# A two-layer decoder trunk: keys turned in pairs, one tile's router logits in column groups, four operations of the first mixer in another order, one piece of expert weights in other buffers

### What is the reference?

```python
x = x + even_mixer(rmsnorm(x, ev_norm), ...)      # layer 0: HGRN2 heads + NSA heads, one output projection
x = x + hier_moe(rmsnorm(x, moe_norm[0]), ...)
x = x + odd_mixer(rmsnorm(x, od_norm), ...)       # layer 1: sliding-window attention, 16 heads, 2 key heads
x = x + hier_moe(rmsnorm(x, moe_norm[1]), ...)

def nsa_mix(...):                                  # 8 query heads, 2 key groups, head size 64
    q = rope_partial(rmsnorm(q, q_gain), pos)
    ks = rope_partial(rmsnorm(ks, k_gain[1]), pos) # selected branch
    kw = rope_partial(rmsnorm(kw, k_gain[2]), pos) # window branch
    ...

def hier_moe(h, w_grp, b_grp, w_exp, b_exp, w_gate, w_up, w_down):
    grp_logits = xt @ w_grp + b_grp                # 4 groups, the best one is taken
    exp_logits = xt @ w_exp + b_exp                # 32 experts, the best 2 of the group
    ...
    hid = silu(xblk @ w_gate[e]) * (xblk @ w_up[e])
    y = hid @ w_down[e]                            # 32 experts, 1024 -> 512 -> 1024
```

### Which lines change?

- The keys are no longer copied twice side by side (`kdup`) before they are turned: two key heads are turned in one 128x128 transpose, and each half of the result is copied out to both halves of `kT`, by ScalarE for the even heads and by VectorE for the odd ones.
- The first tile's logits are computed with the router's weights as the stationary operand and the tokens moving, even and odd k in two column groups, copied out by ScalarE, and added up and turned back by two matmuls. These stand behind the first two steps of the second quarter of the output projection.
- In the first mixer two steps of a value projection go ahead of the compression's second product, `exps(1)` goes behind the square of the recurrence's output, and `scale(0)` is split, its multiplication behind `front(1)`.
- The remaining columns of the first quad's last chunk go into the part of the small-parameter buffer that is no longer read, right behind the last input load of the router. The buffer `TWICE` is then reloaded in plain order.
- The first projection's inputs are scaled in slices of one k, with a signal for each.

```diff
 PARTS = 3
-FIRST_REST = (4, 6, 7, 8, 5, 9, 10)
 LAST_PIECES = ((0, 2048), (2048, 3072), (3072, 3584), (3584, 4096))
...
 SMALL, SMALL_N = columns([
-    ("g0", KD), ("g1", KD), ("g2", KD), ("g3", KD), ("lb", 2 * HG_H), ("hgg", HG_D),
-    ("qg", HD), ("kcg", HD), ("ksg", HD), ("kwg", HD), ("sqg", HD), ("skg", HD),
-    ("pe", 2 * CMP_LEN // 2), ("sink", SW_H), ("rb0", NR), ("rb1", NR),
-    ("rw0", KD * NR), ("rw1", KD * NR), ("w2", 2 * 2 * HD)])
+    ("g0", KD), ("g1", KD), ("g2", KD), ("g3", KD), ("lb", 2 * HG_H),
+    ("sqg", HD), ("skg", HD), ("sink", SW_H), ("rb0", NR), ("rb1", NR), ("rw1", KD * NR),
+    ("w2", 2 * 2 * HD), ("hgg", HG_D), ("qg", HD), ("kcg", HD), ("ksg", HD), ("kwg", HD),
+    ("rw0", KD * NR), ("pe", 2 * CMP_LEN // 2)])
 SMALL_FIRST = SMALL["lb"][1]
...
         rsT, rs_diag = scr[:, 0:S], scr[:, S:2 * S].rearrange("p (a t) -> p a t", a=TT)
-        kdup = scr[:, 0:TT * 4 * 2 * HD].rearrange("p (a k r d) -> p a k r d", a=TT, k=4, r=2)
         lsum = probT[:, 0, :].rearrange("p (h t) -> p h t", h=HG_H)
...
         pickT = scr[:, 5 * S:6 * S]
+        logit_parts = scr[:, 5 * S:5 * S + P]
...
             return TB[:, TABLE["lvl"][0]:TABLE["lvl"][0] + MORE[layer]]
+
+        REST = [CW - HALF - n for n in MORE]
+        assert all(SMALL["w2"][0] + n <= SMALL_N for n in REST)
+
+        def rest(layer):
+
+            return SM[:, SMALL["w2"][0]:SMALL["w2"][0] + REST[layer]]
...
         first_picked = sem("first_picked")
+        parts_done, parts_read = sem("parts_done"), sem("parts_read")
         m_pick, m_pickw_turned, m_pickT = sem("m_pick"), sem("m_pickw_turned"), sem("m_pickT")
...
         xT_part, last_dve, last_act = [sem(f"xT_part{half}") for half in range(2)], sem("last_dve"), sem("last_act")
-        piece_landed, odd_half = [sem(f"piece_landed{f}") for f in range(3)] + [w_landed[TWICE]], sem("odd_half")
+        piece_landed, odd_half = first_landed[0:3] + [w_landed[TWICE]], sem("odd_half")
         stored, down_half_done = sem("stored"), sem("down_half_done")
...
-                def second_half_of_first():
-
-                    sp.wait_ge(chunk_done, done + 6 + QC * at)
-                    sp.dma_start(buffer(TWICE)[:, HALF + MORE[layer]:CW],
-                                 weights[base + QC - 1, :, HALF + MORE[layer]:CW]).then_inc(w_landed[TWICE], 16)
-
                 def last_in_pieces(i):
...
                     again(j, at + 1)
-                second_half_of_first()
-                for j in FIRST_REST:
-                    again(j, at + 1)
+                for j in range(EARLY, QC - 1):
+                    sp.wait_ge(chunk_done, done + QC * at + j + 1)
+                    load(slots[j], row(j, at + 1))
                 sp.wait_ge(route_ready, layer + 1)
...
                 sp.dma_start(more(layer), weights[base + QC - 1, :, HALF:HALF + MORE[layer]]).then_inc(more_landed, 16)
+
+            def rest_of_first(layer, base):
+
+                sp.dma_start(rest(layer), weights[base + QC - 1, :, HALF + MORE[layer]:CW]).then_inc(w_landed[TWICE], 16)
...
                     inputs_half(MOE0)
+                    rest_of_first(0, MOE0)
                     continue
...
                     inputs_half(MOE1)
+                    rest_of_first(1, MOE1)
                     continue
...
                 if slot == TWICE:
-                    pe.wait_ge(w_landed[slot], 32 * i + (16 if j == 5 else 32))
+                    pe.wait_ge(w_landed[slot], 32 * i + (16 if j == 5 and not first else 32))
                 else:
...
                 pe.wait_ge(heads_ready, TT if layer == 0 else G1 + TT)
-                for k in range(ks):
+                k0 = NH if layer == 0 else SW_H
+                for pair in range(ks // 2):
                     for t in range(TT):
-                        mm = pe.transpose(PS[:, kb + k // 2, (k % 2) * S + t * P:(k % 2) * S + (t + 1) * P],
-                                          kdup[:, t, k, :, :].rearrange("p a d -> p (a d)"), ident)
+                        mm = pe.transpose(PS[:, kb, pair * S + t * P:pair * S + (t + 1) * P],
+                                          heads[:, t, k0 + 2 * pair:k0 + 2 * pair + 2, :].rearrange("p a d -> p (a d)"),
+                                          ident)
                 mm.then_inc(k_turned, 1)
...
                     for k in range(KD):
-                        if h == 0 and k % 4 == 0:
-                            pe.wait_ge(gained_dve, k // 4 + 1)
-                            pe.wait_ge(gained_act, k // 4 + 1)
+                        if h == 0:
+                            pe.wait_ge(gained_act if k % 4 >= 2 else gained_dve, k // 4 * 2 + k % 2 + 1)
                         mm = pe.matmul(PS[:, 4 + h // 2, (h % 2) * S:(h % 2 + 1) * S], w[:, h, k, :], xg[:, k, :],
...
+            w_values = cols(landed(7))
+            project(w_values, 4, 0, 512, range(2))
             pe.wait_ge(cmp_parts, 1)
...
-            w_values = cols(landed(7))
-            project(w_values, 4, 0, 512).then_inc(hv_done, 1)
+            project(w_values, 4, 0, 512, range(2, KD)).then_inc(hv_done, 1)
             level(6)
...
-            def out_quarter(layer, n, c, iters):
+            def out_quarter(layer, n, c, iters, ks=range(KD)):
...
                 at = 512 - 256 * (2 - n)
-                for k in range(KD):
+                for k in ks:
                     mm = pe.matmul(PS[:, 7 if n else 5, 0:256], hT[:, k, P:2 * P], w[:, k, at:at + 256],
                                    start=(k == 0), stop=(k == KD - 1))
-                mm.then_inc(chunk_done if n else quarter_done, 1)
+                if KD - 1 in ks:
+                    mm.then_inc(chunk_done if n else quarter_done, 1)
...
-                def logits(t, ks):
+                rw0 = SMALL["rw%d" % layer][0]
+
+                def first_parts(ks):
                     for k in ks:
-                        mm = pe.matmul(PS[:, 4 if t else 6, t * 64:t * 64 + NR], hT1[:, k, :] if t else hT[:, k, 0:P],
-                                       rw[:, k, :], start=(k == 0), stop=(k == KD - 1))
+                        j = 64 * (k % 2)
+                        mm = pe.matmul(PS[j:j + 64, 6, P:2 * P], SM[:, rw0 + k * NR:rw0 + k * NR + 64], hT[:, k, 0:P],
+                                       start=(k < 2), stop=(k >= KD - 2), skip_group_check=True)
+                    return mm
+
+                def first_logits():
+
+                    pe.wait_ge(parts_read, layer + 1)
+                    for j in (0, 64):
+                        mm = pe.matmul(PS[:, 6, 0:NR], logit_parts, ident[:, j:j + NR],
+                                       start=(j == 0), stop=(j == 64), skip_group_check=True)
+                    return mm
+
+                def logits(ks):
+
+                    for k in ks:
+                        mm = pe.matmul(PS[:, 4, 64:64 + NR], hT1[:, k, :], rw[:, k, :],
+                                       start=(k == 0), stop=(k == KD - 1))
                     return mm
...
                 hT_complete(u, 0, 0)
-                logits(0, range(4))
+                first_parts(range(4))
                 hT_complete(u, 0, 1)
-                logits(0, range(4, KD)).then_inc(routed, 1)
+                first_parts(range(4, KD)).then_inc(parts_done, 1)
                 turn_last(u, 0)
-                out_quarter(layer, 1, c, iters)
+                out_quarter(layer, 1, c, iters, range(2))
+                first_logits().then_inc(routed, 1)
+                out_quarter(layer, 1, c, iters, range(2, KD))
                 m = rt[:, 0, :, :]
...
                 hT_complete(u, 1, 0)
-                logits(1, range(4))
+                logits(range(4))
                 turn_last(u, 1)
                 hT_complete(u, 1, 1)
-                logits(1, (4, 5))
+                logits((4, 5))
                 pe.wait_ge(last_hT, layer + 1)
-                logits(1, (6, 7)).then_inc(routed, 1)
+                logits((6, 7)).then_inc(routed, 1)
...
                     pe.transpose(PS[:, b, 2 * P:3 * P], hid[:, e % 2, :], ident).then_inc(m_hid_turned, 1)
-                    w = halves(moe_landed(layer, i, 3 * e + 2))
                     early = first and e == QE - 1
+                    w = None if early else halves(moe_landed(layer, i, 3 * e + 2, first))
                     if early:
...
                             return more(layer)[:, at:at + 256]
+                        if early:
+                            return rest(layer)[:, at - MORE[layer]:at - MORE[layer] + 256]
                         return w[:, q // 2, f, q % 2 * 256:(q % 2 + 1) * 256]
...
                     else:
-                        pe.wait_ge(piece_landed[n], 16 * (layer + 1))
+                        pe.wait_ge(piece_landed[n], 16 * (layer + 2))
                     for j in range(4):
...
                 for k in range(4 * half + 2, 4 * half + 4):
-                    ins = act.activation(xg[:, k, :], xT[:, k, :], ACT.Copy, scale=sm("g0")[:, k:k + 1])
```

(43 more changed lines are left out.)

### What did one profiled run look like?

How to read it: one execution, slowest core, us unless ns; L and a number is a source line. 1 busy time by engine, 2 the same in 40 slices (tenths; PEclk the granted TensorE clock), 3 DMA queues, 4 the chain that set the end, 5 groups by cost and what they waited for, 6 DMA issues and landing times.

```text
span 1128.1 us, 29280 instructions
## 1 busy us (share of the span) xinstructions
PE 855.6 (76%) x13096; PEld 624.6 (55%) x13096; DVE 299.9 (27%) x959; ACT 187.2 (17%) x496; POOL 25.7 (2%) x29
## 2 busy tenths in 40 slices
PE   7999998878565767576759999788575757676666
PEld 6655657656454545454646457666464545454545
DVE  3576735212111101111103865222111111111101
ACT  4333532110000000000103452101100000000000
POOL 1230000000000000000000000000000000000000
PEclk9999999999897979787999999999888888888899
DMA  9964468999999999999999867999999999999997
GB/s 376 430 251 198 187 230 322 427 429 429 433 429 430 430 431 429 432 430 430 429 427 426 325 271 298 408 429 427 430 430 431 430 430 431 430 430 430 431 427 306
DMA packets 34733, 440.93 MB, mean 391 GB/s; under 512 B 3952, under 2 KB 4080, under 8 KB 8048
## 3 DMA queue, kind: packets, MB, share of 16 engines
q1 hardware_dynamic: 34384, 439.89, 92.9%
q10 hardware_dynamic: 288, 0.15, 0.0%
HBM read 438.97 MB, written 1.05 MB: 390 GB/s over the span
## 4 chain that ended last, share of the span: by engine, by line
DMA 53%; PE 34%; DVE 6%; ACT 3%; issue 3%; SPq 1%; DVEq 0%; ACTq 0%
DMA side<-weights 40%; DMA ring<-weights 13%; PE PS L580 9%; PE PS L1033 7%; PE PS L1067 7%; PE PS L757 1%; SPq L357 1%; PE PS L927 1%; PE PS L590 1%; DVE scr L1672 1%; DVE side L1672 1%; DVE side L1918 1%; PE PS L686 1%; PE PS L668 1%; PE PS L784 1%
## 5 line engine op out<-in xcount | busy, mean ns | idle before, releaser
L1033 PE MATMUL PS<-ring,probT 128*32 128x128 f32 x4480 | 149.8, 292 | 60.7 <-DMA ring<-weights 53.6
L1033 PEld LDWEIGHTS PS<-ring,probT 128*32 128x32 f32 x4480 | 132.9, 118 | 75.3 <-DMA ring<-weights 62.8
L1033 PE MATMUL PS<-side,probT 128*32 128x128 f32 x2688 | 105.0, 319 | 65.6 <-DMA side<-weights 62.4
L1033 PEld LDWEIGHTS PS<-side,probT 128*32 128x32 f32 x2688 | 91.1, 129 | 85.9 <-DMA side<-weights 78.6
L580 PE MATMUL PS<-ring,side 128*128 128x512 f32 (+1 forms) x320 | 136.4, 576 | 0.3 <-DVE side L1956 0.3
L1672 DVE TENSOR_TENSOR scr<-scr,PS 128x128 f32<-128x128 f32 x64 | 18.4, 288 | 394.4 <-ACT scr L1570 327.5
L580 PEld LDWEIGHTS PS<-ring,side 128*128 128x128 f32 x320 | 58.7, 190 | 61.0 <-issue 59.8
L2202 DVE COPY probT<-PS 32x256 f32<-32x256 f32 x112 | 47.5, 424 | 166.9 <-PE PS L1067 166.1
L1067 PE MATMUL PS<-side,scr 128*32 128x256 f32 x842 | 70.8, 482 | 24.3 <-DMA side<-weights 19.1
L1067 PE MATMUL PS<-ring,scr 128*32 128x256 f32 x896 | 64.2, 431 | 20.8 <-DMA ring<-weights 11.0
L1576 ACT ACTIVATE probT<-PS 32x256 f32<-32x256 f32 x112 | 41.9, 374 | 226.9 <-PE PS L1067 226.3
(11 more groups left out here) (289 smaller groups left out, 804.1 us busy)
## 6 DMA issues: line engine op xcount, KB each, us to landing
ring<-weights SPq DMA_DIRECT2D x124, 2048.0 KB, 33.9
side<-weights SPq DMA_DIRECT2D x74, 2048.0 KB, 27.1
side<-weights SPq DMA_DIRECT2D x6, 1024.0 KB, 9.6
ring<-weights SPq DMA_DIRECT2D x10, 512.0 KB, 7.2
xn<-weights SPq DMA_DIRECT2D x2, 1024.0 KB, 7.9
ring<-weights SPq DMA_DIRECT2D x2, 1024.0 KB, 8.4
side<-weights SPq DMA_DIRECT2D x5, 256.0 KB, 24.5
xn<-xT_in SPq DMA_DIRECT2D x2, 512.0 KB, 5.5
```

What stands on the lines that cost most here:

```text
L1033: mm = pe.matmul(PS[f * CAP:(f + 1) * CAP, b, up * P:(up + 1) * P], gatherT[:, k, tok], w[:, k, f * P:(f + 1) * P], start=(k == 0), stop=( ...
```

### What were the times without the change?

| | |
|---|---|
| time, median of 3 (lowest, highest) | 1129.77 us (1129.72, 1131.85) |
| profiled execution | 1129.91 us, its span 1128.1 us |
| busy share of PE, PEld, DVE, ACT, POOL | 76%, 55%, 27%, 17%, 2% |
| bytes moved by DMA | 440.93 MB, mean 391 GB/s |
| chain that ended last | DMA 53%, PE 34%, DVE 6%, ACT 3%, issue 3% |
| granted TensorE clock, mean | 0.92 |

### What was predicted before the run?

It took TensorE's chain up to the first freed buffer, then full DMA engines at about 429 GB/s, as the bound. Terms summed to 5.4 us, counted as 5.0 us for overlap with the next wait: 1124.8 us, range 1122.0 to 1127.8.

### What happened to the run time?

Change in run time: -0.51%.

| | before | after |
|---|---|---|
| time, median of 7 (lowest, highest) | 1129.77 us (1128.67, 1131.85) | 1123.74 us (1122.56, 1127.22) |
| ratio, with its 95% interval | | 0.9949 [0.9939, 0.9960] |
| span of the profiled execution | 1128.1 us | 1121.7 us |

The account below looks back on a forecast made before the run.

Parts of the forecast that it names:

- the order of the operations: First mixer, layer 0: reordered operations fill or shorten TensorE's waits; 1.28, 0.76 and 0.4 us, 2.4 us together.
- the moved columns: Load stream: bytes moved from the full stretch into one with idle DMA; 0.9 us in layer 0, 0.6 in layer 1.
- the key transposes: Mixers: half of them go, 0.5 us in layer 0; 0.25 us in layer 1, less 0.1 us for split evacuations.
- the logits: Both routers: first tile's 1.87 us falls to 1.3 us in column groups; 0.25 us counted for each router.
- the slices: Start of the kernel, first projection's inputs scaled by single slices: 0.3 us, an estimate.
- the filled wait: First mixer, layer 0: two value projection steps fill TensorE's idle time for the compression's copy, 1.28 us.
- TensorE's wait on VectorE: First mixer, layer 0: TensorE's wait for VectorE's read of level 8 goes as the scaling moves behind it, 0.76 us.
- the rest: First mixer, layer 0: what else the reordering and the earlier square give, 0.4 us.
- The failed step: Load stream after layer 0's first reload: taken as continuous at about 429 GB/s, so moved columns count 0.9 us there.
- The way to a slower kernel that was named: Routers and first mixer: ScalarE trip delays expert choice about 1 us each, reordering gains cancelled; about 1132 us, slower 0.03.

### Why was the prediction right, and where it was not?

The forecast was 1124.8 us in a range of 1122.0 to 1127.8; the kernel took 1123.74 us (1129.77 before). The direction and the mechanism held: TensorE's chain up to the first reloaded buffer sets when the weight stream becomes continuous, and what is cut there comes off the end. Two terms were forecast too small, the order of the operations (2.4 us, measured 3.1) and the moved columns (1.5 us, measured 2.5 to 3.0). Three were forecast too large, the key transposes, the logits and the slices. These errors partly cancel, so that the total came out as near as 5.0 against 6.0 us is in part luck.

**The main cause** is in two nearly equal parts: the new order of operations in the first mixer lets the first expert free its first buffer 3.1 us earlier, and the columns that are loaded ahead of that instant shorten what follows it. With the order of the first mixer's operations put back alone, the changed kernel took 1126.59 us, 2.9 us more. With the remaining columns put back alone it took 1126.27 us, 2.5 us more, and with those columns moved alone the old kernel took 1126.53 us instead of 1129.56, 3.0 us less.

**The order of the operations** was forecast at 1.28 us for the filled wait, 0.76 us for TensorE's wait on VectorE and 0.4 us for the rest, 2.4 us together. The stretch from the first projection's end to the first reload is 3.1 us longer without it (161.26 against 158.15 us). The two waits were read rightly: both are gone from the trace, and both came back with the old order. The 0.4 us for the rest is the term that was too small. Before the change TensorE also waited 0.4 us for VectorE ahead of a score product and 0.2 us for ScalarE; with the two forecast waits that is 2.6 of the 3.1 us. The square now starts at 113.84 us instead of 118.47, ahead of eight exponentials; whether that gave the remaining 0.5 us was not measured by itself.

**The moved columns** were forecast at their bytes, 0.9 us in layer 0 and 0.6 us in layer 1. From the first reload of layer 0 to the second mixer the changed kernel took 418.16 us, the kernel before 420.33 and the changed kernel with the columns put back 421.06: 2.2 and 2.9 us. From the first reload of layer 1 to the end it was 1.0 and 0.5 us, which fits the bytes, though the two kernels with the columns in the old place differ by 0.5 us there themselves. The failed step is the one that took the stream of layer 0 as full from the first reload on. It was not: for six microseconds behind that reload the kernel before moved 193 to 287 GB/s, while the first buffer came in three pieces; the last transfer ahead of them had landed 1.4 us behind it. A kernel that put the columns back and loaded them a second time, to a place that nothing reads, had 358, 307 and 428 GB/s in three windows of two microseconds there instead of 188, 266 and 246. It took 418.83 us to the second mixer, 1.5 to 2.2 us less than the two kernels with the columns in the old place alone, although it moved 0.39 MB more.

Counted in bytes, that kernel was 0.79 MB ahead after six microseconds, 0.39 MB of it the extra load itself and 0.40 MB other loads. So the columns brought in layer 0 their own bytes, 0.9 us, and about as much again by other loads that came earlier. The rest of what was measured, 0.4 us between the kernel before and the changed one, is within the 0.7 us by which kernels with one load order differ.

Why the other loads came earlier is open. One more transfer in flight over the three pieces is one account (the changed kernel's landed 2.2 us behind its first reload). The other is SyncE's queue: in layer 0 the issue of the second piece ended 1.92 us behind the start of the first in the kernel before and 0.80 us in the changed one, and the third 2.40 and 1.64 us. All six kernels that load the columns ahead of the first reload had the 1.64 us, both that do not the 2.40, and why is open too. Layer 1 speaks for the second account: there the third piece's issue ended after 1.56 us with the extra load and without it, and the extra load added its own 0.26 MB in the first six microseconds (2.00 against 1.75 MB), sped up nothing else and shortened nothing (423.8 against 423.2 us to the end).

The Trainium skill's page "DMA: Bandwidth & Descriptors", section "Bandwidth", has a single transfer of 1 MB, issued from GpSimd, at 341 GB/s and one of 16 MB at 425. The traces here agree in direction only, with 188 to 266 GB/s for pieces of 512 KB and 1 MB issued from SyncE and 429 for the full stream.

**The logits in column groups** were forecast at 0.25 us in each router. With them undone the changed kernel took 1123.20 us, and its stages differ by 0.04 us in layer 0 and 0.13 us in layer 1. The matmuls did shrink (1.87 to 1.09 us plus 0.53 us of folding), but the copy through ScalarE stands ahead of the square that VectorE waits for, so the choice of experts starts 0.33 us later behind the second tile's transposes. The forecast had the trip in view and charged it too little.

**The first projection's inputs in slices** were forecast at 0.3 us and gave nothing that can be seen. TensorE's first product waits for the first 512 KB of weights, in both kernels: it starts at 6.34 us before and at 6.29 us after, and its wait is put down to the weights' transfer, not to the scaling. The stage then ended between 22.41 and 23.36 us in eight profiled executions, with slices (22.52 to 23.36) and without (22.41 and 23.08) alike, a scatter three times the forecast. The first products last up to 0.80 us where the median is 0.38, though the granted clock reads 1.00 (2.4 GHz) in those rows, and how many do so differs from execution to execution: in the second from 10 to 11 us, 7 records in the profile before and 5 in the one after. The Trainium skill, "TensorE: Matmul & The Clock Gate", section "What's actually happening", says that a kernel's first matmuls run at 1.2 GHz and that their number differs between runs of one kernel. The durations here, up to about twice the usual ones, agree with it; the granted clock that the profile shows does not, so the cause of the slow products stays open.

**The key transposes** were forecast at 0.5 us in layer 0 and 0.15 us net in layer 1. Layer 0 measured 0.3 us (161.60 us from the first projection to the first reload with only the columns moved, against 161.26 with everything but the order in place; the difference also holds the logits' 0.04 us, and the transposes were not put back alone). In layer 1 the stretch from the second mixer's start to the load into `spare` became 0.13 us longer (46.26 against 46.13), where ScalarE's copy into `kT` took 0.76 us in two operations instead of 0.59 in one, and the operations behind it came that much later; with the logits' 0.13 us by which that stage's router is shorter, the second mixer and router came out at 99.92 us in both kernels.

The way to a slower kernel that was named, 1 us lost in each router to the trip through ScalarE, has the right place but not the size: 0.33 us of delay, about what the column groups save.

### What carries over to other kernels?

A weight stream is not full because it has been released: where the first reload comes in pieces, look at the GB/s of the first microseconds behind it and at when each piece leaves the queue. Bytes taken out of a full stretch are worth their time at the stream's rate. A transfer laid ahead of a weak stretch can be worth more than its bytes, as in layer 0 here, or just its bytes, as in layer 1, so it has to be measured. And the waits in brackets are a first estimate of what a reordering gives and no ceiling (2.6 us of waits here, 3.1 us gained), while a detour through another engine must be charged to whatever that engine does next on the chain.

### What did the runs show that was not expected?

- A load that nothing reads made the stretch behind it 1.5 to 2.2 us shorter (418.83 against 420.33 and 421.06 us) in layer 0, and no shorter in layer 1.
- Two kernels with the same operations up to there ended their first projection at 22.41 and 23.08 us. Differences of half a microsecond between two executions can arise in the first 20 us alone, so stages are better compared from the end of the first projection on: 161.65 and 161.60 us from there up to the first reload in those two, and 158.15 to 158.19 us in the five kernels that had the new order.
- DMA engines can be 0.78 to 1.07 busy and move 213 to 287 GB/s: in the three microseconds from 187 us the kernel before moved 183 packets, 157 of them under 8 KB, for 0.77 MB. The busy share alone would have called that stretch full.
